# A gated attention and RG-LRU block on eight cores: softmax denominators inverted as eight words a partition by way of DRAM, rotary q and k stored by residue, and a reordered first unit

### Which function is being tuned?

```python
proj = x @ w_in[l] + b_in[l]
q, k, v, g_attn, u_lru, g_lru, gate_logits = jnp.split(proj, SPLIT_POINTS, axis=-1)
q, k = rope(q), rope(k)               # 3 groups x 8 heads x 64
for g, (window, dilation) in enumerate(((128, 1), (512, 4), (2048, 16))):
    o_g, lse_g = dilated_band_attention(q[:, :, g], k[:, :, g], v[:, :, g], window, dilation)
wts = jax.nn.softmax(jnp.stack(lses, axis=0), axis=0)
attn = jnp.sum(wts[..., None] * jnp.stack(outs, axis=0), axis=0)
attn = attn.reshape(B, S, 512) * jax.nn.silu(g_attn)
y_a = attn @ w_attn_proj[l]
u = causal_depthwise_conv(u_lru, conv_w[l], conv_b[l])
h = rg_lru(u, ...)                    # scan over the positions
y_b = (h * jax.nn.silu(g_lru)) @ w_lru_proj[l]
merged = sigmoid(gA) * y_a + sigmoid(gB) * y_b
x = layer_norm(DEEPNORM_ALPHA * x + merged @ w_out[l] + b_out[l])
```

### Which lines change?

Three parts. In the first, one row of denominators for each head (64 times the same row is held) is spread by DMA over 64 partitions of eight words, VectorE inverts these 128 x 8, and the inverse goes by DMA to DRAM and from there, repeated over the 64 partitions, back into ACC; the four steps lie at successive points, so that `finish` of a quarter comes four points later than before. The last quarter of the last pair keeps the full reciprocal. For dilation 4 the steps are done in another order, so that they fill ACC from its front, and the next pair's first half waits for half of the quarters alone. In the second, the rope add writes q and k with each residue's positions side by side, and the scores read them in runs. In the third, the first unit does gate, k, q and v for each tile of x in turn; v of the halo comes last, and the fourth weight is loaded after the first tile of x.

```diff
--- before.py
+++ after.py
@@ -18,6 +18,22 @@
 C_BIN, C_CW, C_CB, C_BR, C_BI, C_LAM, C_FLAG, C_ONE, C_MHALF, NCST = 0, 72, 104, 112, 120, 128, 136, 137, 138, 140
 D_HBIN, D_HBR, D_HBI, D_HSC, D_SC1, D_FBU, D_TMP, D_FBK, D_HST, D_HIN, NCST2 = 0, 72, 80, 88, 96, 104, 112, 128, 140, 148, 156
 B_ID, B_ONES, B_HONES, NCB = 0, 128, 192, 256
+
+
+def in_order(d, c):
+    return 2 * (c % 4) + c // 4 if d == 4 else c
+
+
+def ends(u, k):
+
+
+    out = []
+    for pair in range(4):
+        for q in range(4):
+            p = 10 * u + k - (10 * (3 * pair + 3) + 3 + 2 * q)
+            if 1 <= p <= 4 and (pair, q) != (3, 3):
+                out.append((p, pair, q))
+    return sorted(out, reverse=True)
 
 
 def unit_slots(u):
@@ -29,14 +45,15 @@
     if u % 3 == 0:
         for j in range(4):
             out += [("s", k, "m", 512 * j, 512), ("k", k + 1, "m", 512 * j, 512), ("q", k + 2, "m", 512 * j, 512)]
+            out += [("v", k + 3, d + j, 4, 4)] if u == 0 else []
         out.append(("k", k + 1, "h", 2048 - 128 * d, 128 * d))
         k += 1
     else:
         for j in range(4):
             out += [("k", k, "m", 512 * j, 512), ("q", k + 1, "m", 512 * j, 512)]
         out += [("k", k, "h", 512 * j, 512) for j in (3, 2, 1, 0)] if d == 16 else [("k", k, "h", 2048 - 128 * d, 128 * d)]
-    out += [("v", k + 2, 4 * b, 0, 4) for b in range(d // 4)] if d > 1 else [("v", k + 2, 0, 0, 1)]
-    out += [("v", k + 2, d + 4 * b, 0, 4) for b in range(4)]
+    out += [("v", k + 2, 4 * b, 1, 4) for b in range(d // 4)] if d > 1 else [("v", k + 2, 0, 1, 1)]
+    out += [("v", k + 2, d + 4 * b, 1, 4) for b in range(4)] if u else []
     return out
 
 
@@ -113,6 +130,7 @@
     wo_d = dt("wo", [8, 128, 1024])
     bc_d = dt("bc", [3, 128, 1024])
     y_d = dt("y", [16, 128, 1024], kind="ExternalOutput")
+    rd_d = dt("rd", [4, 128, 8], kind="Internal")
 
     with contextlib.ExitStack() as st:
         sem = lambda name: st.enter_context(nc.semaphore(name))
...
@@ -188,6 +206,8 @@
         t2 = [cv.f32(512) for _ in range(NT2)]
         sgz = cv.f32(512)
         sgt = cv.f32(512)
+        den = cv.f32(8)
+        rcp = cv.f32(8)
         vb = [cv.f32(128) for _ in range(2)]
         UO = 8
         LW = cv.bf16(1024)
@@ -202,6 +222,17 @@
 
             return ap[:, m0:m1] if d == 1 else ap.rearrange("p (m r) -> p r m", r=d)[:, s, m0:m1]
 
+        def to_residues(ap, d, base, width, c0, cols):
+
+            if d == 1:
+                return ap[:, base + c0:base + c0 + cols]
+            v = ap[:, base:base + width].rearrange("p (r m) -> p r m", r=d)
+            return v[:, :, c0 // d:(c0 + cols) // d]
+
+        def v_tiles(ap, lo, step, cnt):
+
+            return ap.rearrange("p (a c) -> p a c", c=128)[:, lo:lo + step * (cnt - 1) + 1:step, :]
+
         def x_keys(kc, d, tile):
 
             if tile < d:
@@ -215,6 +246,7 @@
 
             if d == 1:
                 return ACCv[:, :, 256 * c:256 * c + 256]
+            c = in_order(d, c)
             if d == 4:
                 return ACCv.rearrange("p a (m r) -> p a r m", r=4)[:, :, c // 2, 256 * (c % 2):256 * (c % 2) + 256]
             return ACCv.rearrange("p a (m r) -> p a r m", r=16)[:, :, 2 * c:2 * c + 2, :]
...
@@ -417,13 +453,47 @@
             load_vb(1)
             sp.wait_ge(d_x[4], 16)
             load_tab(1)
+            def gather(pair, q):
+                sp.wait_ge(s_acc, 16 * pair + 8 + 2 * q + 2)
+                if pair or q:
+                    sp.wait_ge(s_rcp, 4 * pair + q)
+                for h in range(2):
+                    row_ = ACC[64 * h:64 * h + 1, 2048 + 512 * q:2560 + 512 * q].rearrange("o (i e) -> o i e", e=8)
+                    sp.dma_start(out=den[64 * h:64 * h + 64, :], in_=row_).then_inc(d_den, 16)
+
+            def keep_inverse(pair, q):
+                sp.wait_ge(s_rcp, 4 * pair + q + 1)
+                if pair or q:
+                    sp.wait_ge(d_inv, 32 * (4 * pair + q))
+                sp.dma_start(out=rd_d[q], in_=rcp).then_inc(d_rd, 16)
+
+            def spread(pair, q):
+                sp.wait_ge(d_rd, 16 * (4 * pair + q + 1))
+                for h in range(2):
+                    flat_ = rd_d[q, 64 * h:64 * h + 64, :].rearrange("(o i) e -> o (i e)", o=1).to_broadcast([64, 512])
+                    sp.dma_start(out=ACC[64 * h:64 * h + 64, 2048 + 512 * q:2560 + 512 * q], in_=flat_).then_inc(d_inv, 16)
+
+            def end_point(u, k):
+                for p, pair, q in ends(u, k):
+                    if p == 1:
+                        gather(pair, q)
+                    elif p == 2:
+                        keep_inverse(pair, q)
+                    elif p == 3:
+                        spread(pair, q)
+
             i = ev = 0
             for u in range(12):
                 if u >= 2:
                     load_vb(u)
-                for kind, k, half, c0, cols in ATT[u]:
-                    if kind == "v":
+                at = points(u)
+                for si, slot in enumerate(SLOTS[u]):
+                    if si:
+                        for p in at[si - 1]:
+                            end_point(u, p)
+                    if slot[0] in "UCRIv":
                         continue
+                    kind, k, half, c0, cols = slot
                     ev += 1
                     if kind == "s":
                         continue
@@ -436,6 +506,10 @@
                     if LAST[TAU[i]][1] == i and TAU[i] + 2 < len(LAST):
                         load_tab(TAU[i] + 2)
                     i += 1
+                for p in at[-1]:
+                    end_point(u, p)
+            for p in range(12):
+                end_point(12, p)
             for s_, v_ in LRU_END:
                 sp.wait_ge(s_, v_)
             for tt in range(4):
@@ -513,9 +588,13 @@
             def scores(u, c):
                 d, ((s0, m0, p0, c0), (s1, m1, p1, c1)) = blocks(u, c)
                 step = 8 * u + c
-                off = 2048 // d
-                kcol = lambda hh, s, m: by_residue(KT[u % 2], d, s, off + m, off + m + 128)[64 * hh:64 * hh + 64]
-                qcol = lambda hh, s, m, cnt: by_residue(QT[u % 2], d, s, m, m + cnt)[64 * hh:64 * hh + 64]
+                per = 2048 // d
+
+                def kcol(hh, s, m):
+                    at = 2048 + per * s + m if m >= 0 else 2048 - 128 * d + 128 * s
+                    return KT[u % 2][64 * hh:64 * hh + 64, at:at + 128]
+
+                qcol = lambda hh, s, m, cnt: QT[u % 2][64 * hh:64 * hh + 64, per * s + m:per * s + m + cnt]
                 if step:
                     pe.wait_ge(s_ex, step)
                 pe.wait_ge(s_rope, ROPES[u])
@@ -578,8 +657,10 @@
                             pe.wait_ge(*freed[n - 3])
                         if kind == "v":
                             for q in range(cols):
-                                tile = half + q
-                                if d == 16:
+                                tile = half + q * c0
+                                if c0 == 4:
+                                    wait_x(2048 + 512 * (half - d), 2560 + 512 * (half - d))
+                                elif d == 16:
                                     wait_x(0 if tile < 16 else 2048, 2048 if tile < 16 else 4096)
                                 elif tile < d:
                                     wait_x(1536, 2048)
@@ -771,7 +852,7 @@
                 step = 8 * u + c
                 act.wait_ge(s_pv, step + 1)
                 if u >= 3:
-                    act.wait_ge(s_fin, 12 * (u // 3))
+                    act.wait_ge(s_fin, 8 * (u // 3) - (4 if c < 4 else 0))
                 d = DILS[TURN[u % 3]]
                 act.activation(out=acc_view(d, c), in_=xy_view(XY[step % 2], d), func=AF.Identity).then_inc(s_acc0, 1)
 
@@ -931,8 +1012,17 @@
                 dve.wait_ge(s_t2, i + 1)
                 if u >= 2:
                     dve.wait_ge(s_S, 8 * (u - 1))
-                dst = QT[u % 2][:, c0:c0 + cols] if kind == "q" else KT[u % 2][:, c0 + (2048 if half == "m" else 0):][:, 0:cols]
-                dve.tensor_tensor(out=dst, in0=PJ[n % 3][:, 0:cols], in1=t2[i % NT2][:, 0:cols], op=ALU.add).then_inc(s_rope, 1)
+                d = DILS[TURN[u % 3]]
+                if kind == "q":
+                    dst = to_residues(QT[u % 2], d, 0, 2048, c0, cols)
+                elif half == "m":
+                    dst = to_residues(KT[u % 2], d, 2048, 2048, c0, cols)
+                else:
+                    dst = to_residues(KT[u % 2], d, 2048 - 128 * d, 128 * d, c0 - (2048 - 128 * d), cols)
+                a, b = PJ[n % 3][:, 0:cols], t2[i % NT2][:, 0:cols]
+                if d > 1:
+                    a, b = a.rearrange("p (m r) -> p r m", r=d), b.rearrange("p (m r) -> p r m", r=d)
+                dve.tensor_tensor(out=dst, in0=a, in1=b, op=ALU.add).then_inc(s_rope, 1)
 
             def accumulate(u, c):
                 step = 8 * u + c
@@ -944,18 +1034,34 @@
                     dve.wait_ge(s_acc, 16 * (u // 3) + 8)
```

(43 more changed lines are left out.)

### What does the profiler show before the change?

How to read it: one execution, slowest core, us unless ns; L and a number is a source line. 1 busy time by engine, 2 the same in 40 slices (tenths; PEclk the granted TensorE clock), 3 DMA queues, 4 the chain that set the end, 5 groups by cost and what they waited for, 6 DMA issues and landing times.

```text
span 1307.8 us, 23786 instructions; the slowest of 8 cores (1301.7 to 1307.8 us)
## 1 busy us (share of the span) xinstructions
PE 1073.6 (82%) x7608; PEld 548.8 (42%) x7608; DVE 792.8 (61%) x1120; ACT 618.1 (47%) x804; POOL 347.4 (27%) x443
## 2 busy tenths in 40 slices
PE   2478988688987588986779883999997799999981
PEld 1144744344653345552537451334433244444430
DVE  0234465675464764556763568499999235666676
ACT  2116656356655356555265654598988121111100
POOL 3225253335343334433252521200001100000001
PEclk9789989899998899999899997999999799999996
DMA  9975341234242424232243310461113900211121
GB/s 161 199 139 157 75 118 57 79 83 138 66 92 62 99 81 124 75 87 77 73 115 91 98 19 1 68 102 25 26 17 44 224 6 22 76 65 65 65 88 74
DMA packets 59752, 109.03 MB, mean 83 GB/s; under 512 B 8048, under 2 KB 32880, under 8 KB 59632
## 3 DMA queue, kind: packets, MB, share of 16 engines
q0 software_dynamic: 23152, 35.20, 17.8%
q1 hardware_dynamic: 36480, 72.32, 17.1%
HBM read 118.95 MB, written 8.39 MB: 97 GB/s over the span
## 4 chain that ended last, share of the span: by engine, by line
PE 60%; DVE 13%; DMA 8%; issue 8%; ACT 5%; POOL 3%; SPq 1%; DVEq 1%; POOLq 0%; ACTq 0%
PE pA L469 21%; DMA s_arena<-s_arena 6%; PE pA L589 5%; PE pB L469 4%; DVE s_arena L952 4%; PE pT L469 3%; PE pB L589 3%; PE pY L715 2%; PE pSS L715 2%; DVE s_arena L935 2%; POOL s_arena L1180 2%; PE pX L469 2%; DMA s_arena<-wlp 2%; ACT s_arena L806 2%; PE pY L560 2%
## 5 line engine op out<-in xcount | busy, mean ns | idle before, releaser
L469 PE MATMUL pA<-s_XT,s_wbf 128*128 128x512 bf16 (+1 forms) x984 | 248.7, 399 | 77.9 <-DVE s_arena L935 54.7
L1180 POOL TENSOR_TENSOR s_arena<-s_arena 128x512 f32<-128x512 bf16 x120 | 140.3, 1170 | 212.8 <-DMA s_arena<-s_arena 208.0
L469 PEld LDWEIGHTS pA<-s_XT,s_wbf 128*128 128x128 bf16 x984 | 96.3, 102 | 208.8 <-issue 117.8
L1188 POOL TENSOR_SCALAR_AFFINE_SELECT s_arena<-s_arena 128x512 bf16<-128x512 bf16 x96 | 68.7, 715 | 275.2 <-ACT s_arena L783 274.9
L469 PE MATMUL pA<-s_XT 128*128 128x512 bf16 x512 | 118.7, 386 | 5.8 <-ACT s_arena L851 5.8
L783 ACT ACTIVATE s_arena<-pSS 128x1024 bf16<-128x1024 f32 x96 | 99.3, 1034 | 44.9 <-PE pSS L537 44.5
L469 PE MATMUL pB<-s_XT,s_wbf 128*128 128x512 bf16 (+1 forms) x360 | 92.0, 402 | 32.3 <-DVE s_arena L935 31.9
L926 DVE SCALAR_TENSOR_TENSOR pA<-pA,s_cst,s_arena 128x512 f32<-128x512 f32 (+1 forms) x79 | 58.5, 741 | 98.1 <-ACT s_arena L806 96.5
L806 ACT ACTIVATE s_arena<-pA,s_cst 128x512 bf16<-128x512 f32 (+1 forms) x79 | 53.1, 674 | 134.2 <-PE pA L469 134.1
L589 PE MATMUL pA<-s_wbf,s_XT 128*128 128x128 bf16 x1488 | 97.4, 225 | 16.5 <-DVE s_arena L935 16.4
L589 PEld LDWEIGHTS pA<-s_wbf,s_XT 128*128 128x128 bf16 x1488 | 93.5, 127 | 27.0 <-issue 23.0
(11 more groups left out here) (164 smaller groups left out, 2004.5 us busy)
## 6 DMA issues: line engine op xcount, KB each, us to landing
s_arena<-tab SPq DMA_DIRECT2D x72, 512.0 KB, 4.0
s_arena<-s_arena SPq DMA_DIRECT2D x232, 64.0 KB, 2.0
s_wbf<-win POOLq DMA_DIRECT2D x56, 256.0 KB, 4.4
s_XT<-xT POOLq DMA_DIRECT2D x8, 1024.0 KB, 43.0
s_arena<-xres SPq DMA_DIRECT2D x16, 512.0 KB, 3.2
y<-s_arena SPq DMA_DIRECT2D x16, 512.0 KB, 2.7
s_XT<-win POOLq DMA_DIRECT2D x16, 256.0 KB, 16.6
s_arena<-win POOLq DMA_DIRECT2D x8, 256.0 KB, 4.9
```

Source lines behind the costliest of these rows:

```text
L469: ins = pe.matmul(dst, lhsT=w[:, 128 * kc:128 * kc + 128], rhs=mov(kc), start=(kc == 0), stop=(kc == 7))
L1180: pool.tensor_tensor(out=t2[i % NT2][:, 0:cols], in0=ks[i % NKS][:, 0:cols], in1=tabs[TAU[i] % NTAB][:, 512 + c0 % 512:512 + c0 % 512 + co ...
L1188: pool.affine_select(out=p[:, :, 0, :], in_=p[:, :, 0, :], pattern=[[0, 4], [-1, 128]], base=0, channel_multiplier=1, compare_op=ALU.is_ge ...
```

### How long did it take before?

| | |
|---|---|
| time, median of 3 runs | 1310.09 us (1308.1 to 1406.8) |
| the profiled execution's own time | 1309.48 us |
| its span (slowest core; all cores 1301.7 to 1307.8) | 1307.8 us |
| busy TensorE / VectorE / ScalarE / GpSimd | 1073.6 / 792.8 / 618.1 / 347.4 us |
| chain of waits: PE / DVE / DMA / issue / ACT / POOL | 60 / 13 / 8 / 8 / 5 / 3% |
| 20 to 94 us (first unit): PE busy, granted clock, DMA share | 43.92 of 74 us, 0.82, 1.02 |
| 240 to 310 us (a pair is finished): PE busy, clock | 52.34 of 70 us, 0.90 |
| 310 to 380 us (next unit): PE busy, clock | 65.88 of 70 us, 1.00 |
| 380 to 450 us (a pair is finished): PE busy, clock | 53.20 of 70 us, 0.85 |
| TensorE's waits for the rope add (L935), whole first part | 125.6 us |

### What was predicted before the run?

TensorE carries the span but loses time where VectorE chains hold its banks. Sum: 1310 - 50 (reciprocals) - 27 (scores) + 9 (adds) + 3 (first unit) + 5 (SyncE) = 1250 us, range 1226 to 1283.

### Did it help?

New time over old: 0.992, so faster.

The changed kernel took 1299.76 us (median) against 1310.09 us: a ratio of 0.992, 95% interval 0.9894 to 0.9946. The profiled execution took 1301.68 us, its span is 1300.1 us. Its cores lie further apart than before: 1277.6 to 1300.1 us, mean 1290.0, against 1301.7 to 1307.8 us, mean 1304.7. The metric takes the slowest core, so of 14.7 us on the mean it shows 7.7. In the other runs, those of a slower state of the chip left out, the cores of the kernel before lie 10 to 27 us apart and those of the changed kernel 21 to 29 us.

The account below looks back on a forecast made before the run.

Parts of the forecast that it names:

- The full reciprocals lie on the path, 50 us: Mid-kernel quarter ends: twelve reciprocals of 3.35 us shrink to eight columns, winning 40 us, plus about 10 us of clock.
- The last stretch gives back what it wins, 0: Last stretch: shared DMA round trip and one remaining full reciprocal cancel what three shorter reciprocals win; 0 us.
- Scores in runs, 27 us: Score matmuls no longer read keys and queries at stride: 22 us won for dilation 16, 5 for dilation 4.
- Adds at stride, +9 us: Rope add reads two operands at stride: 48 adds at dilation 16 cost 0.37 us each, half on the path.
- The first unit, +3 us: First unit: three waits for q's bank of 2 to 3.5 us, four v slots filling idle time; about +3 us.
- SyncE's order, +5 us: SyncE's in-order DMA issue, now also waiting for VectorE, costs 5 us.
- the way to a slower end: SyncE's held queue delays rope swaps, two 5 us waits per fifteen quarters; strided adds double: 1335 us; slower 0.03.

### Why was the prediction wrong?

The prediction was 1250 us, 60 us below the kernel before; the change brought 10 us (1299.76 against 1310.09 us). It had found the large gain, but not that most of it is given back one unit later and at the two ends of the attention part.

**The main cause.** In means of eight cores, each unit counted from the end of the one before, the shorter reciprocal took 39 us out of the three later units of dilation 4 (224.4 to 185.8 us with q and k stored as before), and the scores in runs took 14 us out of those of dilation 1 (191.7 to 177.6 us). Against this stand four costs of the change itself: 13 to 15.5 us in the three units of dilation 16 that follow, into which two ends of each pair had moved; 8.8 us in the last stretch; 6 to 8 us in the second unit, by the new order of the first; and about 15 us by rope adds that read at stride. That is 53 won and 43 to 47 given back, and the rest of the kernel was 4 us shorter on the mean. Each cost is shown by a run. With the moved ends left out, the three units took 205.9 us instead of 216.8: 11 of the 13 to 15.5 us. What makes up the rest of them stays open; the new order of the steps of dilation 4, which acts in the same units, was not tried alone. With full reciprocals for the last pair, the last stretch took 48.1 us instead of 56.9 and the kernel 1292.65 us. With the old first unit, the second took 61.5 us instead of 69.3 and the kernel 1293.3 us. With the residue layout alone on the kernel before, the units of dilation 4 and 16 became 14.8 us longer, and the kernel took 1311.13 us.

**The full reciprocals lie on the path, 50 us.** The prediction counted twelve reciprocals at 3.35 us, 40 us, and 10 us for the clock. The mechanism was right: 3.35 us became 0.20, and TensorE's waits of 5.8 and 7.0 us at a quarter's end became about 2 us. With q and k stored as before, these three units of dilation 4 show both terms, on the mean of the cores: TensorE's busy time fell from 165 to 156 us, at a granted clock of 0.95 instead of 0.88, and its idle time from 59 to 30 us, 29 of the 40. But less the 15.5 us in the units that follow, only 23 us are left of the 50. The step failed where it took the end of a quarter to be over when the reciprocal is. The multiply and the gate, 0.7 us each, are still VectorE's, and for two quarters of each pair they now come at points 1 and 3 of the unit of dilation 16. There they stand in VectorE's order between rope adds, on which TensorE's banks wait. The timeline of the changed kernel in that unit, 301 to 310 us, shows one such place:

```profile
302.68 0.68 DVE L1053 TENSOR_TENSOR s_arena<-s_arena 128x512 f32<-128x512 f32 x1
303.54 0.69 DVE L1056 SCALAR_TENSOR_TENSOR s_AG<-s_arena,s_AG 128x512 bf16<-128x512 f32 x1 [0.18 <-DVE s_arena L1053]
...
304.15 1.12 DVE L969 SCALAR_TENSOR_TENSOR s_arena<-s_arena 128x512 f32<-128x512 f32 x1
...
305.44 1.40 DVE L973 TENSOR_TENSOR_SCAN s_arena<-s_arena,s_cst 128x512 f32<-128x512 f32 x1 [0.17 <-DVE s_arena L969]
...
305.74 2.05 POOL L1287 TENSOR_TENSOR s_arena<-s_arena 128x512 f32<-128x512 bf16 x1
...
307.05 1.29 DVE L980 SCALAR_TENSOR_TENSOR s_arena<-s_arena 128x512 f32<-128x512 f32 x1
...
308.26 0.99 DVE L1025 TENSOR_TENSOR s_arena<-pA,s_arena 128x512 bf16<-128x512 f32 x1
...
309.40 1.01 PE L543 MATMUL pA<-s_XT,s_wbf 128*128 128x512 bf16 x2 [5.39 <-DVE s_arena L1025]
```

The end of a quarter and three operations for the halo of the recurrent branch stand ahead of one rope add in VectorE's order, with hardly a pause, and TensorE idles for 5.39 us. GpSimd's sine product, which the add needs too, ended only 0.47 us before the add began; so the rows show the crowding, and what the ends cost is shown by the run without them. The operations after the end take 1.12, 1.40, 1.29 and, on GpSimd, 2.05 us where 0.68, 1.28, 0.69 and 1.16 us are usual. The Trainium skill, "SBUF — State Buffer", section "Who interferes with whom", says that a VectorE instruction with two inputs in SBUF contends with a GpSimd instruction that reads SBUF; these rows agree with it. Other instructions that the moved ends slow in this way are little of the 11 us: with the ends left out, VectorE was busy for 119.0 us in the three units instead of 132.4 on the mean of the cores, and 11.0 of these 13.4 us are the multiplies and gates themselves (0.96 us each); GpSimd's sine products took 43.7 us instead of 44.0.

**The last stretch gives back what it wins, 0.** The prediction expected the round trips by DMA and the one remaining full reciprocal to cancel what three shorter ones win there. The stretch became 8.8 us longer. The step saw the round trips, but not that nothing else is left for VectorE to do meanwhile: it stood idle for 3.09 and 5.05 us, waiting for DRAM, and TensorE's wait at the end of the stretch was 21.06 us where it is 12.85 us with full reciprocals. The last quarter's full reciprocal, whose data are there, stands behind both waits in VectorE's order.

**Scores in runs, 27 us.** The matmuls, forecast to fall to those of dilation 1, did so: 0.216 to 0.226 us a matmul instead of 0.41 to 0.44. Mis-sized was what the units get from it: 14 us. In the first unit of dilation 1, read on the slowest core of each, TensorE's busy time fell from 44.56 to 38.23 us, the unit only from 48.6 to 44.6 us; the rest turned into waits for the rope add (4.0 us before, 6.3 after). Of the 27 us, 5 were counted for the scores of dilation 4, which run in the units of dilation 16; what these won there was not measured apart.

**Adds at stride, +9 us.** A single add was well guessed (0.37 us longer forecast, 0.69 to 1.01 or 1.06 measured). The term counted the 48 of dilation 16 alone; the 36 of dilation 4 cost as much each. On the path they came to about 15 us, 7.8 of them in the units of dilation 4.

**The first unit, +3 us.** It was expected to wait for q's bank; it ended at 91.4 us instead of 91.0. The cost fell on the unit behind it: with all four weights in use until the end, their buffers come free late, and TensorE waited 3.40 us for a weight. Its granted clock was 0.74 from 91 to 104 us, against 1.00 from 93 to 104 us with the old first unit.

**SyncE's order, +5 us, and as the way to a slower end.** The prediction feared that SyncE, which issues DMAs in order, holds up the rope's swaps at its new waits. In the units of dilation 16 this did not come: with six of the quarters' ways by DMA left out, the three units took 71.8 us each instead of 72.3. For the ways that lie within the units of dilation 4 it was not tried.

**The slowest core.** On the mean of the cores the span of the profiled execution fell by 14.7 us, on the slowest by 7.7. The cores of the profiled execution before lay 6 us apart, those of the one after 22. Most of that growth is the luck of one execution: in the other executions of like time the cores of the kernel before lie 10 to 27 us apart, those of the changed kernel 21 to 29, and over these the mean fell by 12 to 14 us and the slowest core by 9 to 11. The 4 us less in the rest of the kernel come mainly from three cores, on which it took 453 to 455 us (461 to 464 before) and which have the shortest spans; on the slowest core it took 464 us, as before. Why these cores are faster there stays open.

### What carries over to other kernels?

When an engine's long operation is taken off the path, follow the work that remains behind it: here two short operations per quarter, put off by four points, landed in a unit that was already tight and cost about a third of what the shorter reciprocal had won. The round trip by DMA was hidden where something else ran behind it; at the end of a phase it stood in the open (8.8 us), with an item that was ready behind the one that waited. And the finer interleave, which keeps more weights live to the end of a unit, moved its price to the next unit's first load.

### What did the runs show of the hardware?

Reading two float32 operands at stride costs VectorE about half as much again, alike for strides of 4 and 16 elements (1.06 and 1.01 us against 0.69 for 128x512), one of the two being in PSUM; writing the bfloat16 result at stride costs 2.43 us, 3.5 times as much. The scores' matmuls took 0.41 to 0.44 us with bfloat16 operands read at a stride of 16 elements, and 0.216 to 0.226 us in runs.

A full float32 reciprocal of 128x512 takes 3.35 us, five times a tensor-tensor operation of the same size (0.69), and 128x8 takes 0.20 us.
